# Expert projections: one product of 512 columns for the high weights, halves of the bank summed on VectorE

**Trace summary.** How to read it: one execution, slowest core, us unless ns; L and a number is a source line. 1 busy time by engine, 2 the same in 40 slices (tenths; PEclk the granted TensorE clock), 3 DMA queues, 4 the chain that set the end, 5 groups by cost and what they waited for, 6 DMA issues and landing times.

```text
span 3569.9 us, 65570 instructions
## 1 busy us (share of the span) xinstructions
PE 3537.8 (99%) x22726; PEld 3256.2 (91%) x22726; DVE 2590.1 (73%) x4727; ACT 1584.1 (44%) x2206; POOL 1011.8 (28%) x430
## 2 busy tenths in 40 slices
PE   9999999999999999999999999999999999999999
PEld 7888888888888889999999999888899999998887
DVE  7968787877784466665379677888753697668887
ACT  3222323223322355456555555444465655554443
POOL 0000000000000000035688776000167787770000
PEclk9999999999999999999999999999999999999999
DMA  7545444555453334664467666777755576667776
GB/s 257 190 160 172 158 145 138 172 179 156 158 170 106 101 95 123 197 217 133 153 202 239 220 220 222 258 254 252 248 161 157 157 247 216 220 226 249 250 254 212
DMA packets 203269, 682.50 MB, mean 191 GB/s; under 512 B 22497, under 2 KB 24673, under 8 KB 193889
## 3 DMA queue, kind: packets, MB, share of 16 engines
q1 hardware_dynamic: 174162, 570.31, 49.1%
q10 hardware_dynamic: 28944, 109.98, 8.8%
HBM read 643.50 MB, written 36.70 MB: 191 GB/s over the span
## 4 chain that ended last, share of the span: by engine, by line
PE 94%; DVE 3%; ACT 1%; DMA 1%; issue 0%; SPq 0%; DVEq 0%; ACTq 0%
PE bank L615 29%; PE bank L617 29%; PE bank L616 29%; PE bank L1256 2%; PE bank L873 1%; DMA acts_in<-acts_spill 1%; PE bank L851 1%; DVE low L1838 1%; DVE stick L2315 1%; PE bank L718 0%; PE bank L719 0%; PE bank L723 0%; PE bank L663 0%; DMA x<-in_x 0%; PE bank L863 0%
## 5 line engine op out<-in xcount | busy, mean ns | idle before, releaser
L576 POOL TENSOR_TENSOR low<-raw,high 128x1024 fp32r<-128x1024 f32 x426 | 1011.6, 2381 | 2208.5 <-ACT high L1340 1829.4
L1340 ACT ACTIVATE high<-raw 128x1024 fp32r<-128x1024 f32 x1040 | 1092.8, 1056 | 1211.2 <-PE bank L617 867.6
L615 PE MATMUL bank<-h_lo,high 128*128 128x256 f32 (+1 forms) x4080 | 1249.5, 306 | 4.3 <-DVE sb_v L2249 1.6
L616 PE MATMUL bank<-h_hi,high 128*128 128x256 f32 (+1 forms) x4080 | 1246.0, 305 | 0.0
L617 PE MATMUL bank<-h_hi,low 128*128 128x256 f32 (+1 forms) x4080 | 1246.0, 305 | 0.0
L615 PEld LDWEIGHTS bank<-h_lo,high 128*128 128x128 f32 x4080 | 779.7, 191 | 38.9 <-issue 3.1
L616 PEld LDWEIGHTS bank<-h_hi,high 128*128 128x128 f32 x4080 | 779.7, 191 | 32.7 <-issue 0.7
L617 PEld LDWEIGHTS bank<-h_hi,low 128*128 128x128 f32 x4080 | 779.8, 191 | 32.0
L1838 DVE TENSOR_TENSOR low<-raw,high 128x1024 fp32r<-128x1024 f32 x618 | 739.7, 1218 | 21.9 <-ACT high L1340 21.3
L615 PE MATMUL bank<-low,weighed_hi 128*128 128x512 f32 x1024 | 388.8, 380 | 2.4 <-DVE weighed_lo L1838 2.2
L616 PE MATMUL bank<-high,weighed_hi 128*128 128x512 f32 x1024 | 388.1, 379 | 0.0
(11 more groups left out here) (339 smaller groups left out, 4560.6 us busy)
## 6 DMA issues: line engine op xcount, KB each, us to landing
raw<-in_experts SPq DMA_DIRECT2D x512, 512.0 KB, 3.3
raw<-in_w SPq DMA_DIRECT2D x176, 512.0 KB, 4.1
late_raw<-in_mod_late ACTq DMA_DIRECT2D x64, 1024.0 KB, 4.9
acts_spill<-acts_out ACTq DMA_DIRECT2D x128, 256.0 KB, 2.3
acts_in<-acts_spill SPq DMA_DIRECT2D x128, 256.0 KB, 3.5
raw<-in_w_in SPq DMA_DIRECT2D x56, 512.0 KB, 4.2
raw<-in_w SPq DMA_DIRECT2D x64, 384.0 KB, 3.2
raw<-in_w SPq DMA_DIRECT2D x64, 320.0 KB, 3.6
```

The lines of the kernel that those rows point to most:

```text
L576: pool.tensor_tensor(low[:, col], raw[:, col], high[:, col].bitcast(f32), ALU.subtract)\
L615: pe.matmul(out, a[0], b[1], start=start, stop=False, **more)
L616: pe.matmul(out, a[0], b[0], start=False, stop=False, **more)
L1340: act.activation(high[:, slot * UNIT:(slot + 1) * UNIT], raw[:, slot * UNIT:(slot + 1) * UNIT], ACT.Copy)\
```

**Starting point.**

- time, median of 3 runs: 3578.19 us (3572.25 to 3578.74)
- the profiled execution: span 3569.9 us, granted TensorE clock 0.998
- PE, DVE, ACT, POOL busy, whole span: 99%, 73%, 44%, 28%
- chain that ended last: PE 94%, DVE 3%, ACT 1%, DMA 1%
- trips of layer 1, 1936 to 2224 us (288.00 us): PE 287.88 us busy, DVE 198.20, ACT 160.51, POOL 226.39
- in the trips: one GELU of a unit (ACT, 128x256): mean 384 ns
- ACT `high`, POOL `low` of one unit: mean 1053 ns, 2379 ns
- ACT copy of `spread` (128x512): mean 588 ns

**Computes.**

```python
def peer_ffn(h, w_pq, sub_keys, expert_u, expert_v):
...
    gate = jax.nn.softmax(best_s, axis=-1).astype(h.dtype)
...
        u = jnp.take(expert_u, ic, axis=0)
        a = jnp.einsum('cd,chkd->chk', hc, u)
        w = gc * jax.nn.gelu(a, approximate=False)
        return jnp.einsum('chk,chkd->cd', w, jnp.take(expert_v, ic, axis=0))
```

**Modification.** It acts on the 96 units of the trips alone, in both layers. The tokens' high and low parts become one tile, and `high` meets both in one product of 512 columns, which fills both halves of the bank; `low` by the high part is added to the first half as before. So a unit has 16 products, 8 of 512 and 8 of 256 columns. ScalarE copies the second half of the bank to a new tile, VectorE adds the first half to it, and ScalarE takes the GELU from the sum. TensorE waits for that sum where it waited for the GELU. ScalarE makes the next `high` between its copy and the GELU. VectorE's loop is ordered by units now: the two first one-hot steps come ahead of the sums of units 0 and 1, the others behind `collect`.

```diff
+        h2_parts = h2_area.take("h2_parts", 2 * KD * TOK, f32r)
+        h2_both = h2_parts.rearrange("p (b k a t) -> p k b t a", b=2, k=KD, a=2)
...
+                def hidden_both(e):
+
+                    wait("hidden_added")
+                    w = take()
+                    bank = ps[e % 2]
+                    for k in range(KD):
+                        tile = slice(k * P, (k + 1) * P)
+                        pe.matmul(bank.rearrange("p (b t a) -> p b t a", b=2, a=2), w[0][:, tile], h2_both[:, k],
+                                  start=(k == 0), stop=(k == KD - 1), skip_group_check=True)
+                        mm = pe.matmul(pairs_of(bank[:, 0:TOK]), w[1][:, tile], in_pairs(h2_hi[:, k, :]), start=False,
+                                       stop=(k == KD - 1), skip_group_check=True)
+                    mm.then_inc(unit_used, 1)
...
+                pe.wait_ge(S["gelu_done"], T["gelu_done"].value(2))
+                T["gelu_done"].next(TRIP * TRIPS)
...
                     for e in range(TRIP):
-                        hidden(e)
+                        hidden_both(e)
                         if e in SPREAD_BEHIND:
                             spread(SPREAD_BEHIND.index(e))
...
+                def keep_hidden(j):
+
+                    wait("unit_used")
+                    act.activation(hidden_sum[:, j % 2, :], ps[j % 2][:, TOK:2 * TOK], ACT.Copy).then_inc(S["hidden_kept"], 1)
+                    T["hidden_kept"].next()
+
+                def held_sum(j):
+
+                    wait("hidden_added")
+                    if j % 2 == 0:
+                        wait(f"spilled{j // 2 % 2}", 16)
+                    act.activation(by_halves(acts_out[:, j % 4, :]), unpaired(hidden_sum[:, j % 2, :]), ACT.Gelu)                        .then_inc(S["gelu_done"], 1)
+                    T["gelu_done"].next()
...
                     for j in range(TRIP):
-                        held(j)
-                        if j % 2:
-                            spill(j, i * (TRIP // 2) + (ROUTING // 2 + j // 2))
+                        keep_hidden(j)
                         if j in SPREAD_BEHIND:
                             g = SPREAD_BEHIND.index(j)
                             keep_spread(g, i * (SPREAD * TRIP_GROUPS) + SPREAD * g)
+                        refill()
+                        held_sum(j)
+                        if j % 2:
+                            spill(j, i * (TRIP // 2) + (ROUTING // 2 + j // 2))
...
+                def add_hidden(e):
+
+                    wait("hidden_kept")
+                    kept = hidden_sum[:, e % 2, :]
+                    dve.tensor_tensor(kept, ps[e % 2][:, 0:TOK], kept, ALU.add).then_inc(S["hidden_added"], 1)
+
...
-                    for g in range(TRIP_GROUPS + 1):
-                        token = i * (SPREAD * TRIP_GROUPS) + SPREAD * g
-                        if g < TRIP_GROUPS:
-                            hot(g, token)
-                        if g:
-                            collect(g - 1, token - SPREAD)
-                        if g < TRIP_GROUPS:
+                    token = lambda g: i * (SPREAD * TRIP_GROUPS) + SPREAD * g
+                    for e in range(TRIP):
+                        if e < 2:
+                            hot(e, token(e))
                             wait("hot_ready")
+                        add_hidden(e)
+                        if e in SPREAD_BEHIND:
+                            g = SPREAD_BEHIND.index(e)
+                            collect(g, token(g))
+                            if g + 2 < TRIP_GROUPS:
+                                hot(g + 2, token(g + 2))
+                                wait("hot_ready")
```

More of the change, by code:

```diff
@@ L205, in two_blocks @@
         arena_at, arena_cols = acts_at + ACTS, NK * TOK
-        assert arena_at + arena_cols <= room, (arena_at + arena_cols - room)
+        kept_at = arena_at + arena_cols
+        assert kept_at + 2 * TOK <= room, (kept_at + 2 * TOK - room)
+        hidden_sum = Area(kept_at, 2 * TOK).take("hidden_sum", 2 * TOK, b=2)
         def arena(first=0):
@@ L307, in two_blocks @@
         row_parts, row_bias, row_roots, row_inverse = [stats[:, 52 + c:52 + c + n] for c, n in ((0, 4), (4, 2), (6, 2), (8, 2))]
-        h2_hi = h2_area.take("h2_hi", KD * TOK, f32r, k=KD)
-        h2_lo = h2_area.take("h2_lo", KD * TOK, f32r, k=KD)
+        h2_parts = h2_area.take("h2_parts", 2 * KD * TOK, f32r)
+        h2_hi, h2_lo = [h2_parts[:, b * KD * TOK:(b + 1) * KD * TOK].rearrange("p (k t) -> p k t", k=KD) for b in range(2)]
+        h2_both = h2_parts.rearrange("p (b k a t) -> p k b t a", b=2, k=KD, a=2)
         hot = Area(0, HOT).take("hot", HOT)
@@ L439, in two_blocks @@
             "spilled0", "spilled1", "acts_back0", "acts_back1",
-            "gelu_done", "weighted", "rows_done", "rows_copied", "row_copied", "rows_flipped",
+            "hidden_kept", "hidden_added", "gelu_done", "weighted", "rows_done", "rows_copied", "row_copied", "rows_flipped",
             "act_step", "dve_step",
@@ L1267, in _ @@
                     mm.then_inc(S["choice_flipped"], 1)
-                with repeat(pe, TRIPS, all_t, {"unit_used": TRIP, "gelu_done": TRIP, "hot_ready": TRIP_GROUPS,
+                pe.wait_ge(S["gelu_done"], T["gelu_done"].value(2))
+                T["gelu_done"].next(TRIP * TRIPS)
+                with repeat(pe, TRIPS, all_t, {"unit_used": TRIP, "hidden_added": TRIP, "hot_ready": TRIP_GROUPS,
                                                "spread_copied": TRIP_GROUPS}):
                     for e in range(TRIP):
-                        hidden(e)
+                        hidden_both(e)
                         if e in SPREAD_BEHIND:
@@ L1349, in _ @@
             T["spread"].n = 2
+            T["hidden_added"].n = 2
             def square(x, sq, k, cols, first=None):
@@ L1719, in _ @@
                 with repeat(act, TRIPS, all_t, {"unit_used": TRIP, "gelu_done": TRIP, "spread": TRIP_GROUPS,
+                                                "hidden_kept": TRIP, "hidden_added": TRIP,
                                                 "spilled0": 4 * TRIP, "spilled1": 4 * TRIP}) as i:
                     for j in range(TRIP):
-                        held(j)
-                        if j % 2:
-                            spill(j, i * (TRIP // 2) + (ROUTING // 2 + j // 2))
+                        keep_hidden(j)
                         if j in SPREAD_BEHIND:
@@ L2017, in _ @@
             credit = {"mod_added": 2, "product_ready": 2, "residual_added": 2, "gelu_done": 2,
-                      "spread_copied": 2, "spread": 2, "mod_used_dve": JUNK, "late_used": 1}
+                      "spread_copied": 2, "spread": 2, "hidden_added": 2, "mod_used_dve": JUNK, "late_used": 1}
             for c, name in enumerate([name for name, n in credit.items() for _ in range(n)]):
@@ L2528, in collect @@
                     T["spread_copied"].next()
+                def add_hidden(e):
+                    wait("hidden_kept")
+                    kept = hidden_sum[:, e % 2, :]
+                    dve.tensor_tensor(kept, ps[e % 2][:, 0:TOK], kept, ALU.add).then_inc(S["hidden_added"], 1)
                 hold()
                 with repeat(dve, TRIPS, all_t, {"spread": TRIP_GROUPS, "hot_ready": TRIP_GROUPS, "rows_ready": TRIP_GROUPS,
-                                                "spread_kept": TRIP_GROUPS, "spread_copied": TRIP_GROUPS}) as i:
-                    for g in range(TRIP_GROUPS + 1):
-                        token = i * (SPREAD * TRIP_GROUPS) + SPREAD * g
-                        if g < TRIP_GROUPS:
-                            hot(g, token)
-                        if g:
-                            collect(g - 1, token - SPREAD)
-                        if g < TRIP_GROUPS:
-                            wait("hot_ready")
+                                                "spread_kept": TRIP_GROUPS, "spread_copied": TRIP_GROUPS,
+                                                "hidden_kept": TRIP}) as i:
+                    token = lambda g: i * (SPREAD * TRIP_GROUPS) + SPREAD * g
+                    for e in range(TRIP):
+                        if e < 2:
+                            hot(e, token(e))
+                            wait("hot_ready")
+                        add_hidden(e)
[5 more added lines that the diff above has]
+                                wait("hot_ready")
                 def weigh(m, j):
```

**Predicted.** TensorE was taken to set the pace where the change acts, with VectorE's sums late in the trips. Saved starts, waits in trips and losses behind them summed to -10 + 18 + 5 = +13 us: 3590 us predicted, between 3568 and 3606.

**Effect.** Run time went up by 0.71%.

The kernel after takes 3599.99 us (median of 5 runs, 3598.41 to 3606.33), the one before 3573.96 us beside it: ratio 1.0071, 95% interval 1.0061 to 1.0082, or 26 us more. The profiled execution has a span of 3597.0 us, 27.1 more, and the same granted clock, 0.998.

The account below looks back on a forecast made before the run.

Parts of the forecast that it names:

- The wide product: TensorE's units in the trips: eight fewer starts, 0.05 us less per unit, about 10 us over 192 units.
- The sum's own time: VectorE's sum of 256 columns: some 0.42 us, by the 0.69 us of 512 columns.
- The waits in the trips: TensorE waits for late sums of units 4 and 5: 1.1 us lost per trip, 18 us in 16 trips.
- Behind the trips: First output waits about 1 us for the sum, 1.2 for a weighing; late low part 0.5: 5 us, both layers.
- The way to the other side: One-hot steps overlap more, TensorE never waits within the trips: 3571 us; faster by over 0.2% was given 0.15.

**Why the prediction was right, and where its sum was short.**

**The main cause.** The change made the kernel 26 us slower because VectorE's sum entered a queue that was already full where it stands. In a unit with a spread VectorE needs 3.62 us for the sum, collecting and the two instructions of a one-hot step, TensorE 3.07. Four such steps run without a gap; then TensorE waits for the sums of units 4 and 5. Take load from VectorE and leave everything else, the gated rows made for one token of four in six of eight steps, and the kernel takes 3572.6 us, not 3600.0, with trips of 35.01 us, not 36.68 (a trip is twelve units, taken from its third spread to the third of the next). That kernel leaves the weights of the other three tokens out of its result. Leave out the sum and its path, and a trip takes the same 35.01 us. So it is VectorE's load ahead of the sum, not the wide product and not the length of the way over ScalarE. The load is too much only in the order of the change: with all of it kept and three orders altered, a trip took 35.01 us too (below).

**The wide product** was predicted to save 10 us, 0.05 us a unit by the distance between starts of products: 0.217 us for 512 columns against 0.112 for 256. Right. A unit fell from 2.68 to 2.62 us, and the kernel before with the product alone took 3565.0 us beside 3575.9, 11 us less. The Trainium skill, "VectorE: DVE Perf Modes", section on the TRN2 errata, gives a product as 6 cycles more than its columns; at 2.4 GHz that would be 216 ns for 512 and 109 ns for 256, an estimate from that page, and the trace agrees within 3%.

**The sum's own time** was predicted as about 0.42 us, from the 0.69 us of 512 columns. Right: 0.425 us in 192 instructions. The Trainium skill, "VectorE: DVE Perf Modes", has in the same section on the TRN2 errata a formula for an fp32 addition (151 cycles more than the columns, at 0.96 GHz), which gives 424 ns as an estimate; the trace agrees.

**The waits in the trips**, TensorE held up by sums that VectorE's queue brings late, were predicted for the right units, 4 and 5, at the right place (about 18 us into the trip), but at 1.1 us a trip, 18 us in all. Measured against the trip without a sum they are 36.68 - 35.01 = 1.67 us, and about 3.1 us in the first trip of a layer (38.18 against 35.11); from first to last spread, where both layers take 269.28 us without a sum, they are 14.4 + 15.2 = 29.6 us. This is the term that was mis-sized. The two waits that were predicted are 0.75 and 0.45 us by the starts, 1.2 us for the 1.1. Three things were missing. The chain was followed on VectorE alone: ScalarE's queue was not. A late sum holds the GELU behind it, the GELU holds the next unit's copy, and VectorE waits 1.55 us for that copy while its own work stands behind; a third wait of TensorE, 0.16 us at unit 10, comes after it. And a product that restarts after a wait takes 0.31 to 0.32 us to the next start, not 0.22: 0.1 us more for each of the three. The first trip of a layer, 1.4 us dearer than the others, wasn't told apart. With less load on VectorE the trips had none of the three waits.

**Behind the trips** a loss of 5 us was predicted, because the first two weighings now stand behind the last sum. The first output waited 2.35 us longer in layer 1 and 2.37 in layer 2, close to the predicted 1 us for the sum and 1.2 for the weighing; with the two weighings ahead of the last two sums the first output followed at once. The fifth output unit was later by another 2.06 and 1.36 us, where 0.5 was allowed for both layers; together 8.1 us. The two layers have different reasons. In layer 1 TensorE waited 2.32 us ahead of the fifth unit, with VectorE waiting for stored values. Moving the weighings didn't remove that wait (1.69 us), and leaving out the sum altogether kept it too (1.65 us); most of the lateness is that the read of those values took longer from issue to use, 5.74 us for 4.16, and why it did stays open. In layer 2 TensorE hardly waited there: its granted clock fell after the rest ahead of the first output, and the first output unit took 4.22 us instead of 2.59. The prediction had neither.

**The sum**: -11 + 29.6 + 8.1 = 26.7 us, against -10 + 18 + 5 = 13. The direction and the mechanism were right, the size was half of the measured one. Both losses fell short, so it was the width of the range that held the result, not errors that cancelled. There is some luck in how near 3600.0 us lies to the predicted 3590: the kernel before took 3574.0 us beside it, 4 us less than the 3578.2 that the prediction started from.

**The way to the other side**, no waits in the trips and 3571 us, needed another order, not other work. With all the work kept, but spreads behind units 1, 3, 4, 6, 7, 8, 9 and 10, the first weighings ahead of the last sums, and each GELU behind the next unit's copy, spread copy and rounding of weights, the kernel took 3570.7 us, 0.14% under the kernel before (0.04 to 0.24%). The place of the GELU mattered most among what was separated: right behind the next copy, all else equal, the time was 3586.0 us and a trip 35.87 us, because the spread's copy then stood behind it. Setting the spreads apart alone, behind units 1, 2, 4, 5, 7, 8, 9 and 10, gave 10 us (3590.0 us). Whether the GELU's move alone, with the spreads where the change left them, would do was not tried.

**What to carry to other kernels.**

When work moves to an engine with idle time, compare its step with the step of the engine it serves in the stretch where both are densest, not over the loop: here VectorE was busy for 187 of 240 us and late, since 3.62 us stood against 3.07 in four units in a row, and in another order it was busy for 198 of 240 us and not late. Then follow the lateness through every in-order queue that it enters: an instruction that waits for a late result should stand last, behind all that others wait for. In this kernel that move alone was worth 15 us (3586.0 to 3570.7). And a trip length with the suspected path left out (35.01 us here) is a cheap yardstick: an order is good when the full kernel reaches it.

**What the runs showed of the hardware.**

TensorE's clock can fall after a short rest and make it dearer. Behind the trips after the change TensorE rested for 2.06 us in layer 2, until 3250.86 us, and about 1 us after it resumed the granted clock went from its upper level, 2.4 GHz, to its lower one, 1.2 GHz (the stretches of TensorE's clock there: start and end, length, busy time and instructions of PE, PEld, DVE, ACT, POOL, then the granted clock, the share of the DMA engines and GB/s; the product that ended the rest stands first):

```profile
3250.86 0.48 PE L618 MATMUL bank<-low,weighed_hi 128*128 128x512 f32 x1 [2.06 <-DVE weighed_lo L1874]
...
3249.00:3251.00 2.00, 0.14 (x1) 0.14 (x2) 1.71 (x5) 1.50 (x3) 0.00 (x0) 1.00 0.00 0
3251.00:3253.00 2.00, 2.00 (x8) 1.64 (x9) 1.97 (x5) 0.00 (x0) 0.00 (x0) 0.75 0.35 131
3253.00:3255.00 2.00, 2.00 (x6) 1.64 (x5) 1.22 (x2) 0.00 (x0) 0.00 (x0) 0.50 0.42 104
3255.00:3258.00 3.00, 3.00 (x14) 2.58 (x13) 2.64 (x5) 1.06 (x1) 0.00 (x0) 0.93 0.79 273
```

Seven products of 512 columns started 0.43 us apart there, against 0.22 at the upper level, which cost about 1.5 us. The rest of the same length in layer 1, until 2236.25 us, was followed by a clock of 1.00 throughout. The other runs show the same: just behind the trips the ten traces have 19 rests of TensorE of 1.65 us or more. After eight of them (1.91 to 2.60 us) seven or eight products ran at 0.43 us, after the other eleven (1.65 to 2.32 us) none did. What decides it isn't shown.
